# Order of convolution taps, query and key copies and a state update in the mixers of a hybrid decoder layer

**Trace summary.** One profiled execution on the slowest core, in us unless ns is written; L12 is line 12 of the kernel. 1 busy time (PEld: TensorE's weight loads), 2 busy tenths in 40 slices (PEclk: granted clock), 3 DMA queues, 4 the chain that ended last, 5 costly groups with the idle time before them and its releaser, 6 DMA issues. The chain is left out here.

```text
span 1678.0 us, 25861 instructions
## 1 busy us (share of the span) xinstructions
PE 1601.5 (95%) x9861; PEld 1414.1 (84%) x9861; DVE 998.6 (60%) x1435; ACT 752.8 (45%) x1480; POOL 257.1 (15%) x331
## 2 busy tenths in 40 slices
PE   7999999999899989999998899999999999999997
PEld 7989888888678988999877777777777779999997
DVE  3478879996555655334437875555555556363544
ACT  4556666765434545333336633222222234353533
POOL 2013323432201122122222300000000000000000
PEclk9999999999998999999999999999999999999999
DMA  6533233334538644444534332222222237557463
GB/s 190 126 108 97 70 112 84 89 101 145 162 98 228 178 129 122 139 146 119 166 124 151 113 101 76 88 76 76 75 76 76 75 104 217 172 179 238 140 205 94
DMA packets 286267, 212.46 MB, mean 127 GB/s; under 512 B 34483, under 2 KB 272927, under 8 KB 284722
## 3 DMA queue, kind: packets, MB, share of 16 engines
q1 hardware_dynamic: 281538, 194.04, 38.9%
q0 software_dynamic: 4608, 16.78, 3.0%
HBM read 185.47 MB, written 26.32 MB: 126 GB/s over the span
## 5 line engine op out<-in xcount | busy, mean ns | idle before, releaser
L3069 DVE TENSOR_TENSOR ring_lo<-f_raw_d,ring_hi 128x512 fp32r<-128x512 f32 x144 | 92.4, 646 | 132.6 <-ACT ring_hi L2886 132.4
L980 PE MATMUL bank<-next_hi,panel_hi 128*128 128x384 f32 (+1 forms) x432 | 149.9, 347 | 2.1 <-DVE panel_lo L744 1.3
L2886 ACT ACTIVATE ring_hi<-f_raw_d 128x512 fp32r<-128x512 f32 x144 | 85.4, 594 | 130.2 <-PE f_bank L3299 118.4
L2277 DVE TENSOR_TENSOR panel_lo<-panel_raw,panel_hi 128x1024 fp32r<-128x1024 f32 x62 | 80.9, 1305 | 102.3 <-ACT panel_hi L2168 102.1
L980 PE MATMUL bank<-next_hi,panel_lo 128*128 128x384 f32 (+1 forms) x432 | 139.7, 323 | 0.0
L980 PE MATMUL bank<-next_lo,panel_hi 128*128 128x384 f32 (+1 forms) x432 | 139.6, 323 | 0.0
L744 DVE TENSOR_TENSOR panel_lo<-panel_raw,panel_hi 128x1024 fp32r<-128x1024 f32 x65 | 83.7, 1287 | 58.4 <-ACT panel_hi L558 58.2
L2833 POOL TENSOR_SCALAR f_stpost<-f_stpost 128x1 f32<-128x1 f32 x12 | 5.2, 436 | 714.2 <-ACT f_sq_out L2994 711.7
L2878 ACT ACTIVATE ring_hi<-f_T 128x512 fp32r<-128x512 f32 x88 | 55.4, 630 | 111.8 <-PE f_bank L3259 107.9
L558 ACT ACTIVATE panel_hi<-panel_raw 128x1024 fp32r<-128x1024 f32 x66 | 69.8, 1058 | 68.0 <-PE bank L980 65.3
L2414 PE MATMUL b_bank<-next_hi,panel_hi 128*128 128x384 f32 x256 | 93.8, 366 | 2.3 <-ACT xm L1468 2.3
(11 more groups left out here) (620 smaller groups left out, 4645.9 us busy)
## 6 DMA issues: line engine op xcount, KB each, us to landing
panel_raw<-w_in SPq DMA_DIRECT2D x108, 256.0 KB, 3.3
f_raw_d<-w_down SPq DMA_DIRECT2D x48, 512.0 KB, 3.9
panel_raw<-w_xq SPq DMA_DIRECT2D x24, 512.0 KB, 4.0
panel_raw<-w_xo SPq DMA_DIRECT2D x24, 512.0 KB, 4.1
f_raw<-w_gate SPq DMA_DIRECT2D x11, 1024.0 KB, 5.3
f_raw<-w_up SPq DMA_DIRECT2D x11, 1024.0 KB
a_rows<-f_sg SPq DMA_DIRECT2D x11, 1024.0 KB, 3.9
f_raw_d<-w_down SPq DMA_DIRECT2D x24, 384.0 KB, 3.5
```

The costliest lines, as they stand in the source:

```text
L980: mm_ = pe.matmul(bank[s2][:, 0:w], a[:, s2, k, :], b[:, k, 0:w], start=(k == 0 and m == 0), stop=(k == KT - 1 and m == 2))
L2277: dve.tensor_tensor(w_lo[:, (n + 1) % 2], raw[:, (n + 1) % NRAW], w_hi[:, (n + 1) % 2].bitcast(F32), ALU.subtract).then_inc(S["lo_done"], 1)
L2886: act.activation(ring_hi[:, n % RING, 0:kt], raw_d[g % 4][:, kt * (c % 2):kt * (c % 2) + kt], ACT.Copy).then_inc(S["hi_done"], 1)
L3069: dve.tensor_tensor(ring_lo[:, s, 0:kt], raw_d[u // 2 % 4][:, kt * (c % 2):kt * (c % 2) + kt], ring_hi[:, s, 0:kt].bitcast(F32), ALU.subtr ...
```

**Old kernel.**

| before | us, or share |
|---|---|
| median of 3 runs (lowest, highest) | 1677.28 (1674.54, 1680.06) |
| TensorE busy | 1601.5 (95%) |
| VectorE busy | 998.6 (60%) |
| ScalarE busy | 752.8 (45%) |
| VectorE busy in 240 to 330 us | 85.13 of 90 |
| VectorE busy in 330 to 372 us | 38.82 of 42 |
| TensorE idle before scores, until a row rest (`next_lo`), 90 to 240 us | 2.8, in 2 waits |
| TensorE idle before row turns, put down to issue, 90 to 240 us | 2.2, in 2 waits |
| TensorE idle before scores, until the query copy, 330 to 372 us | 1.0, once |
| TensorE idle before row turns, until a row rest, 330 to 372 us | 1.7, once |
| TensorE idle before turned probabilities, until the state update, 260 to 270 us (chunk 4) | 0.5, once |
| the same, 290 to 300 us (chunk 5) | 1.2, once |
| granted clock of TensorE, 230 to 235 us (group 2's first panel) | 0.66 |

**Computes.**

```python
h = rmsnorm(x, g_mix_pre)
z, xbc_raw, dt_raw, q, k, v = split(h @ w_in)
# SSD: causal convolution of width 4, then the scan in chunks of 128 tokens
xbc = silu(conv_b + sum(up[:, j:j + l] * conv_w[j] for j in range(4)))     # up: xbc_raw behind its last 3 rows
y_diag = einsum(cb, decay_in, xdt)                   # inside a chunk
states = chunk_states + decay_chunk * states         # from chunk to chunk
y = gated_group_rmsnorm(y_diag + y_off + xs * d_skip, z, g_ssd_norm)
# attention over a window of 128 tokens, with a learned sink per head
p = exp(s - m) / (sum(exp(s - m)) + exp(sink - m))
mix = concat([y, p @ v]) @ w_out
# cross-attention reads mem_k, mem_v = rmsnorm(mem, g_mem) @ w_xk, @ w_xv
```

**Modification.** In `first` (chunks 0 and 3) the four first taps that stood ahead of the query copy go behind it and the row copies, and the other four go from ahead of the scores to behind them. In `second` the state update goes ahead of the next chunk's gates. In `memory_first` (chunk 6) queries and keys are copied a panel quarter or two earlier, ahead of the first taps, and the second four taps go behind the scores and the attention output of the next panel.

```diff
     def first(c, g, now, new):
 ...
-            (0, 0): [("tT", *now[3]), ("tT", *now[4]), ("hT", *now[3]), ("cv0", c + 1, 0)],
-            (0, 1): [("tT", *now[5]), ("kq", c), ("un", c - 1), ("hT", *now[4]), ("hT", *now[5])],
-            (0, 2): [("cv0", c + 1, 4), ("sc", c, 0), ("tap", c + 1, 1)],
+            (0, 0): [("tT", *now[3]), ("tT", *now[4]), ("hT", *now[3])],
+            (0, 1): [("tT", *now[5]), ("hT", *now[4]), ("kq", c), ("un", c - 1), ("hT", *now[5])],
+            (0, 2): [("cv0", c + 1, 0), ("sc", c, 0)],
+            (0, 3): [("cv0", c + 1, 4), ("tap", c + 1, 1)],
 ...
     def second(c, g, now, new):
 ...
-            (4, 0): [("pv", c, 0)], (4, 1): [("usq", c)], (4, 2): [("gates", c + 1), ("cvt", c + 1)], (4, 3): [("cs", c)],
+            (4, 0): [("pv", c, 0)], (4, 1): [("usq", c)], (4, 2): [("cs", c), ("gates", c + 1), ("cvt", c + 1)],
 ...
     def memory_first(c, g, now, new):
 ...
             (0, 0): [("tT", *now[2]), ("hT", *now[2])],
-            (0, 1): [("cv0", c + 1, 0), ("tT", *now[3]), ("un", c - 1)],
-            (0, 2): [("hT", *now[3]), ("cv0", c + 1, 4)],
-            (0, 3): [("kq", c)],
-            (1, 0): [("uT", c - 1), ("sc", c, 0), ("pv", c - 1, 1)],
+            (0, 1): [("tT", *now[3]), ("un", c - 1), ("kq", c)],
+            (0, 2): [("hT", *now[3]), ("cv0", c + 1, 0)],
+            (1, 0): [("uT", c - 1), ("sc", c, 0), ("pv", c - 1, 1), ("cv0", c + 1, 4)],
             (1, 1): [("tap", c + 1, 1)],
```

**Effect.** Change in run time: +0.56%.

The changed kernel is slower: 1685.19 us (median of 7 runs, 1679.42 to 1690.13) against 1674.88 us (median of 7 runs, 1672.26 to 1681.20) for the kernel before. The ratio is 1.0056, with a 95% interval of 1.0035 to 1.0076, which on 1674.88 us is 5.9 to 12.7 us.

The account below looks back on a forecast made before the run. The prediction took TensorE to bound the kernel, with VectorE nearly as full. Its terms, 1.5 + 0.6 + 4 - 0.5, gave 5.6 us slower, taken as 5 for absorption in gaps: 1682.3 us, range 1676 to 1688.

Parts of the forecast that it names:

- the forecast side: Whole kernel: slower by over 0.3% had chance 0.45, within 0.3% 0.43, faster by over 0.3% 0.12.
- Less wait ahead of the scores in the groups: First panel of groups 1 and 2: the 1.44 us wait before the scores shrinks by about 0.6 us.
- Group 1 loses 1.5 us because the panel rest comes after TensorE wants it: Group 1: panel rest done near 115.1 us, where TensorE opened that panel at 113.48; 1.5 us lost.
- the clock only as a way for the change to gain: Group 2's first panel: shorter idle stretches keep TensorE's clock up and VectorE's late taps land in gaps, for 1674 us.
- Group 2 loses 0.6 us and gains 0.5 by the state update: Group 2 loses an estimated 0.6 us by the late taps; the state update ahead of the gates saves about 0.5 once.
- The memory panels lose 4 us: Memory panels: tap begins at 354 to 355 instead of 349.94 us; TensorE gets the diagonal product about 4 us later.
- The 1.0 us that the earlier query copy saves in the memory panel: First memory panel: the query copy's 1.0 us wait goes, but the later wait for the diagonal product swallows the saving.
- Some is absorbed in gaps behind: Behind the delays: gaps take up some of the 5.6 us sum, so 5 us was forecast.

Follow-up runs that it names:

- memory copies early: Kernel before with only the query and key copies of the first memory panel moved ahead of the last row copy; 1677.14 us, ratio 1.0004.
- memory panels alone: Kernel before with only the change's new order of the first memory panels (`memory_first`); 1681.17 us, ratio 1.0027.

**Why the prediction was right, and what it mis-sized.**

The main cause: the change puts the second four of the eight first convolution taps behind the exponentials of the scores. VectorE's next tap needs all eight, so it starts 3.0 us later in group 1 and 4.2 us later in the memory panels, each counted from the row turns ahead of it, and whatever VectorE does behind it is late: the panel rest in the groups and, in the memory panels, the masked decay products that TensorE needs. Moved alone, with everything else as before, that half made the kernel 6.7 us slower (ratio 1.0039, 1.0026 to 1.0052). Put back in the groups, with the memory panels in their old order, the same change is 5.6 us faster than the kernel before (0.9971, 0.9958 to 0.9984). A second cause shows only in the memory panels: with that half put back there too, the kernel is as quick as before (1675.47 against 1676.94 us) but not quicker, for those panels still lose 3.2 us. Their early key copy then keeps ScalarE idle for 1.73 us, with all the taps behind it.

The prediction was 1682.3 us, 5 over before, in a range of 1676 to 1688 us. The measured 1685.19 us lies in it, on the forecast side. Point by point:

- Less wait ahead of the scores in the groups, forecast 0.6 us each: right. The waits went from 1.44 and 1.33 us to 0.72 and 0.28. The earlier copies, with the first four taps behind them, saved this; with the second four put back ahead of the scores the two waits stayed as short.
- Group 1 loses 1.5 us because the panel rest comes after TensorE wants it: the mechanism and the size of the delay were right, the term for the group was too small. TensorE opened that panel 1.48 us later than before, behind a stall of 1.97 us for the panel rest. But the group lost 3.2 us, and about 1.7 of them came behind the stall, where TensorE's clock fell (0.69 between 115 and 120 us). The prediction had the clock only as a way for the change to gain.
- Group 2 loses 0.6 us and gains 0.5 by the state update: measured 0.6 lost in all, against 115.00 us in a kernel with the old order there, whose clock did not fall. That the net came near the forecast is partly luck, since two terms were off in opposite directions. The state update took away a wait of 1.15 us rather than 0.5: the 0.5 us that the sum took from the table of waits is the wait for chunk 3's state, which the change does not move and which stayed at 0.46. Without that gain the new order of the first panel lost about 1.7 us (0.6 and 1.15), where the forecast had 0.6; the late half, moved alone, cost the group 2.1 us.
- The memory panels lose 4 us: right, 4.2 us. The tap began at 354.97 us (354.2 counted from the last row turn, which was 0.8 us later than in the profile before), in the forecast stretch of 354 to 355, and the diagonal product came 4.23 us later. VectorE did its work without a gap between the tap and those products, so nothing was caught up. TensorE's delay was split on the way between waits for the evacuation of the two key banks (1.8 and 1.3 us), which ScalarE did behind the late taps; the prediction had not named those.
- The 1.0 us that the earlier query copy saves in the memory panel: it was not there to be saved, and not, as the prediction had it, swallowed only later. With the copies alone moved, the wait for them went and 1.3 us came up at the very next place, where the last turned row's rest was now late (it ended at 345.83 us, and TensorE went on at 345.93), because its copy stood behind the key copy.
- "Some is absorbed in gaps behind": wrong. From chunk 6's product to the end of the mixers both kernels took 51.19 us.

The profiles put the loss in the mixers at 6.45 us, of which about 1.7 us is the clock's fall in group 1, while 1.56 us of such a fall in group 2 stand in the profile before. Without either fall the new order costs about 6.3 us by the profiles, an estimate from these three numbers, where the forecast's sum had 5.6. The medians differ by 10.3 us and the interval goes from 5.9 to 12.7. What may lie between 6.45 and the ratio's 9.4 us was not located; the unchanged stages behind the mixers took from 1259.4 to 1266.1 us in the eight profiles, so one profile can't settle it.

The Trainium skill, in "TensorE: Matmul & The Clock Gate", section "Architectural detail: the array is 16× 32×32, not 1× 128×128", says that ScalarE's and VectorE's queues are strictly first in, first out. This trace agrees for VectorE: in the memory panels the sum under the softmax had its last input at 353.13 us, while VectorE stood idle in front of the tap until 354.97, and it started only at 357.50, behind the tap.

**What to carry to other kernels.**

When work is moved out of a wait on one engine, look at what reads its last piece: here four taps of 1.64 us were moved behind the exponentials, which shortened no wait by itself, and the consumer of all eight, on an engine that was 92% busy in the memory panels before, slipped by up to 4.2 us with everything queued behind it. Put such fillers into idle time that lies ahead of a wait, not behind it: the changed kernel's ScalarE stood idle for 2.13 us before the exponentials of group 1, and with the second half put there the idle time was 0.58 us and the exponentials started no later behind the row turns. And undo a mixed change piece by piece: its earlier copies and state update in the groups were together worth 5.6 us, hidden by the late half and by the new order of the memory panels.

**What the runs showed of the hardware that was not expected.**

A fall of TensorE's granted clock is partly chance. In group 2's first panel, three kernels with the same order there had 0.66 (before), 0.70 (memory copies early) and 1.00 (memory panels alone) between 230 and 235 us, and the fall cost 1.56 us of the group. In group 1, behind waits of 1.97 and 1.95 us for the panel rest, it fell in two kernels with the changed order there (0.69 and 0.76 between 115 and 120 us), and behind a wait of 1.94 us in a third, which had only the second half of the taps moved, it stayed at 1.00. What tells these apart was not found.
